# A turned expert loop with an end of its own, in a hybrid decoder trunk with top-2-of-8 experts

## The diff under test

The body of the loop is turned: for every pair after the first it begins with what was the end of the pair before (gather of the pair at hand, transposes and the last two downs of the previous one). After the loop stands an end of its own: no gather and no splits for a pair that does not exist; the last two downs one after the other; h is added in PSUM by matmuls with the identity (`keep`), with the scatter on top; y is scaled and split in halves of 512 columns; the squares and the final multiplies read PSUM, and the last token tile is multiplied and stored in halves. Three loads of units for a missing pair are gone. The weight buffers are six instead of seven, and as 66 is a multiple of 6, their addresses are constants on ScalarE and VectorE.

```diff
--- before.py
+++ after.py
@@ -49,7 +49,7 @@
 CH = FF // 256
 UNIT = 2048
 RAW = 4
-RAW_E = 7
+RAW_E = 6
 HL = 3
 NSEM = 11
 EU = 3 * CH
@@ -57,6 +57,7 @@
 CH2 = 2 * CH
 EU2 = 2 * EU
 PAIR_Y = 3 * CH + 2
+assert EU2 % RAW_E == 0
 AHEAD = 3
 XSCALE = 128.0 ** -0.5
 SPACE = 207 * 1024
@@ -120,6 +121,7 @@
 NNORM = 5
 FIRST_BANKS = (3, 4, 6, 7)
 NEXT_BANKS = (6, 7, 6, 7)
+LAST_BANKS = (slice(6, 8), slice(0, 3, 2))
 
 
 def trunk(nc, x, mem, units, w_dt, w_router, gains, convw, rows, ffn_row, final_row, out):
@@ -151,7 +153,7 @@
         zs = sb("zs", [P, NT, 512])
         cbm = sb("cbm", [P, 2, 2, P])
         xtok = sb("xtok", [P, NT, D])
-        assert at["xtok"] >= at["raw"] + 4 * UNIT * (RAW_E - 1) and RAW_E * UNIT * 4 <= at["xtok"] + 4 * NT * D
+        assert RAW_E * UNIT * 4 <= at["xtok"] - at["raw"]
         whi = sb("whi", [P, HL, UNIT], F32R)
         wlo = sb("wlo", [P, HL, UNIT], F32R)
 
@@ -301,6 +303,7 @@
             ("e_silu", "e_act", "e_turn", "e_hi", "e_lo", "e_yhi", "e_ylo", "e_sc", "e_add"))
         u_turned, u_hi_out, u_lo_out = sem("u_turned"), sem("u_hi_out"), sem("u_lo_out")
         g0_ps, g0_silu, g0_hi, g0_lo = (sem(n) for n in ("g0_ps", "g0_silu", "g0_hi", "g0_lo"))
+        last_down, last_yhi, last_ylo, last_sc = (sem(n) for n in ("last_down", "last_yhi", "last_ylo", "last_sc"))
         final_made, stored = sem("final_made"), sem("stored")
         act_chain, dve_chain, pool_chain = sem("act_chain"), sem("dve_chain"), sem("pool_chain")
 
@@ -387,23 +390,20 @@
                 load(u)
             for u in range(MOE0, MOE0 + NSEM):
                 sp.wait_ge(lo_made, u - RAW_E + 1)
-                if slot_of(u) == RAW_E - 1 and u < MOE0 + RAW_E:
-                    sp.wait_ge(normed, 2 * ((DEPTH - 1) * NNORM + N_MEM) + NT)
                 load(u)
             load_experts(MOE0 + NSEM, NE * EU // NSEM - 1)
 
-            load_again(NUNITS, AHEAD, PASS)
             sp.wait_ge(r_done, 1)
             n_more = sp.value_load(visits_i[0:1, 0:1], min_val=NE // 2 - 1, max_val=NE - 1)
             with sp.If(n_more > NE // 2 - 1):
+                load_again(NUNITS, AHEAD, PASS)
                 load_experts(NUNITS + AHEAD, PASS // NSEM - 1, PASS)
                 rest = NUNITS + AHEAD + PASS - NSEM
                 load_again(rest, NSEM - AHEAD, PASS)
-                load_again(NUNITS + PASS, AHEAD, 2 * PASS)
-            for t in range(NT):
-                sp.wait_ge(final_made, t + 1)
-                sp.dma_start(out[P * t:P * t + P, :], xn[:, t, :]).then_inc(stored, 16)
-            sp.wait_ge(stored, 16 * NT)
+            for n, (t, c) in enumerate(((0, slice(0, D)), (1, slice(0, 512)), (1, slice(512, D)))):
+                sp.wait_ge(final_made, n + 1)
+                sp.dma_start(out[P * t:P * t + P, c], xn[:, t, c]).then_inc(stored, 16)
+            sp.wait_ge(stored, 16 * 3)
 
 
         @block.gpsimd
@@ -830,16 +830,13 @@
 
                     return add if first else m * scale + (scale + add)
 
-                at_slot = [at(EU2, RAW + s) % RAW_E for s in range(RAW_E)]
-                slots = at_slot if first else [act.snap(a) for a in at_slot]
-
                 def split_e(j):
                     act.wait_ge(landed[(MOE0 + j) % NSEM], at(16 * EU2 // NSEM, 16 * ((MOE0 + j) // NSEM + 1)))
                     act.wait_ge(unit_used, at(EU2, MOE0 + j - HL + 1))
 
 
                     act.sem_inc(unit_begun, 1)
-                    act.activation(whi[:, (MOE0 + j) % HL, :], raw_e[:, bass.ds(slots[j % RAW_E], 1), :],
+                    act.activation(whi[:, (MOE0 + j) % HL, :], raw_e[:, (RAW + j) % RAW_E, :],
                                    ACT.Copy).then_inc(hi_made, 1)
 
                 def slots_out(n):
@@ -868,6 +865,17 @@
                         gathered(b + 1, b, FIRST_BANKS[b])
                     hT_out(0)
                     split_e(4)
+                else:
+
+                    for b in range(2):
+                        gathered(at(4, b + 1), b, 6 + b)
+                    hT_out(-1)
+                    split_e(0)
+                    for b in range(2, 4):
+                        gathered(at(4, b + 1), b, 4 + b)
+                    split_e(1)
+                    y_half(at(EU2, MOE0))
+                    split_e(2)
                 for c in range(1 if first else 0, CH2):
                     if c:
                         split_e(3 * c + 2)
@@ -885,19 +893,10 @@
                         y_half(at(EU2, MOE0 + PAIR_Y))
                     if c and 3 * c + 4 < EU2:
                         split_e(3 * c + 4)
-                    if c == CH2 - 1:
-                        for b in range(2):
-                            gathered(at(4, b + 5), b, 6 + b)
-                    hT_out(c)
+                    if c < CH2 - 1:
+                        hT_out(c)
                     if c == 0:
                         split_e(4)
-
-                split_e(EU2)
-                for b in range(2, 4):
-                    gathered(at(4, b + 5), b, 4 + b)
-                split_e(EU2 + 1)
-                y_half(at(EU2, MOE0 + EU2))
-                split_e(EU2 + 2)
 
             pair(0, True)
             act.wait_ge(r_done, 1)
@@ -906,11 +905,17 @@
                 act.activation(silu_one[:, :], one[:, 0:1], ACT.Silu)
                 pair(m, False)
 
+            act.wait_ge(e_turn, n_more * CH2 + CH2)
+            act.activation(hT_hi[:, 1, 0, :], ps[:, 3, 0:256], ACT.Copy).then_inc(e_hi, 1)
+            for a in range(2):
+                act.wait_ge(last_down, a + 1)
+                act.activation(y_hi[:, 512 * a:512 * a + 512], ps[:, 4 + a, :], ACT.Copy,
+                               scale=wslot[:, 0:1]).then_inc(last_yhi, 1)
             i = DEPTH * NNORM
             for t in range(NT):
-                act.wait_ge(e_add, n_more * 8 + (2 * t + 7))
-                act.activation(xn[:, t, :], h[:, t, :], ACT.Square,
-                               accum_out=ss[:, 4 * i + t:4 * i + t + 1]).then_inc(sumsq, 1)
+                act.wait_ge(last_sc, 3 + t)
+                act.activation(junk[:, D * t:D * t + D].rearrange("p (a b) -> p a b", a=2), ps[:, LAST_BANKS[t], :],
+                               ACT.Square, accum_out=ss[:, 4 * i + t:4 * i + t + 1]).then_inc(sumsq, 1)
 
 
         @block.vector
@@ -1397,12 +1402,9 @@
 
                     return add if first else m * scale + (scale + add)
 
-                at_slot = [at(EU2, RAW + s) % RAW_E for s in range(RAW_E)]
-                slots = at_slot if first else [dve.snap(a) for a in at_slot]
-
                 def split_e(j):
                     dve.wait_ge(hi_made, at(EU2, MOE0 + j + 1))
-                    dve.tensor_tensor(out=wlo[:, (MOE0 + j) % HL, :], in0=raw_e[:, bass.ds(slots[j % RAW_E], 1), :],
+                    dve.tensor_tensor(out=wlo[:, (MOE0 + j) % HL, :], in0=raw_e[:, (RAW + j) % RAW_E, :],
                                       in1=whi[:, (MOE0 + j) % HL, :].bitcast(F32),
                                       op=ALU.subtract).then_inc(lo_made, 1)
 
@@ -1428,6 +1430,17 @@
                     split_e(3)
                     hT_out(0)
                     split_e(4)
+                else:
+
+                    for b in range(2):
+                        gathered(at(4, b + 1), b, 6 + b)
+                    hT_out(-1)
+                    split_e(0)
+                    for b in range(2, 4):
+                        gathered(at(4, b + 1), b, 4 + b)
+                    split_e(1)
+                    y_half(at(2, 0))
+                    split_e(2)
                 for c in range(1 if first else 0, CH2):
                     if c:
                         split_e(3 * c + 2)
@@ -1461,26 +1472,28 @@
                         dve.wait_ge(w_ps, at(2, 2))
                         select(lambda v: bass.ds(at(2, v + 2), 1))
 
-                split_e(EU2)
-                for b in range(2, 4):
-                    gathered(at(4, b + 5), b, 4 + b)
-                split_e(EU2 + 1)
-                y_half(at(2, 2))
-                split_e(EU2 + 2)
-
             pair(0, True)
             dve.wait_ge(r_done, 1)
             n_more = dve.value_load(visits_i[0:1, 0:1], min_val=NE // 2 - 1, max_val=NE - 1)
             with dve.Fori(0, n_more) as m:
                 pair(m, False)
-            for i in range(4):
-                add_y(n_more * 8 + (i + 5), i)
+            dve.wait_ge(e_hi, n_more * CH2 + CH2)
+            dve.tensor_tensor(out=hT_lo[:, 1, 0, :], in0=ps[:, 3, 0:256], in1=hT_hi[:, 1, 0, :].bitcast(F32),
+                              op=ALU.subtract).then_inc(e_lo, 1)
+            for a in range(2):
+                c = slice(512 * a, 512 * a + 512)
+                dve.wait_ge(last_yhi, a + 1)
+                dve.scalar_tensor_tensor(y_lo[:, c], ps[:, 4 + a, :], wslot[:, 0:1], y_hi[:, c].bitcast(F32),
+                                         ALU.mult, ALU.subtract).then_inc(last_ylo, 1)
 
             i = DEPTH * NNORM
             dve.wait_ge(frow_in, 16)
```

(81 more changed lines are left out.)

## The computation

```python
def swiglu(u, w_gate, w_up, w_down):                 # D_FF = 2816
    return (jax.nn.silu(u @ w_gate) * (u @ w_up)) @ w_down

def moe_ffn(u, w_router, w_gate, w_up, w_down):      # 8 experts
    logits = (u @ w_router).astype(jnp.float32)
    top_val, top_idx = lax.top_k(logits, TOP_K)      # TOP_K = 2
    top_w = jax.nn.softmax(top_val, axis=-1)
    combine = jnp.sum(jax.nn.one_hot(top_idx, N_EXPERTS) * top_w[..., None], axis=-2)
    out = jnp.zeros_like(u)
    for e in range(N_EXPERTS):
        out = out + combine[..., e:e + 1] * swiglu(u, w_gate[e], w_up[e], w_down[e])
    return out

        h = h + moe_ffn(u, moe_router[j], moe_w_gate[j], moe_w_up[j], moe_w_down[j])
    return rmsnorm(h, final_norm)
```

## Baseline

| | us |
|---|---|
| time before, median of 3 | 1598.98 (1597.94 to 1600.86) |
| the profiled execution, its own time | 1597.5 |
| its span in the trace | 1595.6 |
| TensorE (PE) busy | 1558.8 (98%) |
| VectorE (DVE) busy | 1214.2 (76%) |
| ScalarE (ACT) busy | 1012.4 (63%) |
| share of queue q1 in the time of 16 DMA engines | 67.3% |

### One profiled run, no edit

The page is one execution under the profiler, slowest core; times in us unless marked ns, Lnnn a source line. Parts: engine busy times, 40 slices in busy tenths (PEclk is TensorE's granted clock), DMA queues, the critical chain, the costliest instruction groups (busy, mean ns, idle before and its releaser), DMA issues.

```text
span 1595.6 us, 24337 instructions
## 1 busy us (share of the span) xinstructions
PE 1558.8 (98%) x9120; PEld 1364.7 (86%) x9120; DVE 1214.2 (76%) x1097; ACT 1012.4 (63%) x1011; POOL 80.2 (5%) x80
## 2 busy tenths in 40 slices
PE   8999999999998999999999999999999999999997
PEld 7899999799998899999778888888888888888885
DVE  5596775645445497675788998989989899898997
ACT  5773645544445674645567777777777777777775
POOL 3021100000000112100000000000000000000000
PEclk9999999999999999999999999999999999999998
DMA  7334454355553334456469999899989999899993
GB/s 270 133 125 175 176 190 154 134 185 184 185 185 131 132 133 159 185 187 236 159 235 375 363 362 350 340 374 358 368 326 348 374 353 372 314 352 371 356 372 127
DMA packets 57245, 407.14 MB, mean 255 GB/s; under 512 B 6848, under 2 KB 6976, under 8 KB 8272
## 3 DMA queue, kind: packets, MB, share of 16 engines
q1 hardware_dynamic: 56304, 402.92, 67.3%
q0 software_dynamic: 864, 3.21, 0.6%
HBM read 405.06 MB, written 1.05 MB: 255 GB/s over the span
## 4 chain that ended last, share of the span: by engine, by line
PE 89%; DVE 4%; ACT 4%; issue 2%; POOL 0%; DMA 0%; DVEq 0%; ACTq 0%; POOLq 0%
PE ps L1491 27%; PE ps L1493 27%; PE ps L1492 27%; PE ps L2002 1%; ACT whi L842 1%; DVE wlo L1405 1%; PE ps L1558 1%; PE ps L1719 1%; DVE wlo L924 1%; ACT whi L491 0%; PE ps L1574 0%; PE ps L1635 0%; PE ps L1955 0%; PE ps L1954 0%; PE ps L1781 0%
## 5 line engine op out<-in xcount | busy, mean ns | idle before, releaser
L1405 DVE TENSOR_TENSOR wlo<-raw_e,whi 128x2048 fp32r<-128x2048 f32 x264 | 604.3, 2291 | 76.4 <-ACT whi L842 68.5
L842 ACT ACTIVATE whi<-raw_e 128x2048 fp32r (+1 forms) x264 | 504.9, 1914 | 52.4 <-PE ps L1493 39.0
L924 DVE TENSOR_TENSOR wlo<-raw,whi 128x2048 fp32r<-128x2048 f32 x114 | 271.3, 2386 | 126.1 <-ACT whi L491 125.8
L491 ACT ACTIVATE whi<-raw 128x2048 fp32r<-128x2048 f32 x114 | 218.0, 1915 | 111.7 <-PE ps L1493 110.8
L1491 PE MATMUL ps<-whi,xn_r 128*128 128x512 f32 x696 | 278.4, 400 | 1.8 <-issue 1.5
L1493 PE MATMUL ps<-wlo,xn_r 128*128 128x512 f32 x696 | 272.2, 391 | 0.0
L1491 PE MATMUL ps<-u_hi,whi 128*128 128x256 f32 x944 | 270.2, 286 | 1.8 <-DVE u_lo L960 1.3
L1492 PE MATMUL ps<-whi,o_both 128*128 128x512 f32 x696 | 271.3, 390 | 0.0
L1492 PE MATMUL ps<-u_hi,wlo 128*128 128x256 f32 x944 | 267.4, 283 | 0.0
L1493 PE MATMUL ps<-u_lo,whi 128*128 128x256 f32 x944 | 267.3, 283 | 0.0
L1491 PEld LDWEIGHTS ps<-u_hi,whi 128*128 128x128 f32 x944 | 181.3, 192 | 8.0 <-issue 5.4
(11 more groups left out here) (319 smaller groups left out, 2037.0 us busy)
## 6 DMA issues: line engine op xcount, KB each, us to landing
raw_e<-units SPq DMA_DIRECT2D x267, 1024.0 KB, 5.7
raw<-units SPq DMA_DIRECT2D x115, 1024.0 KB, 4.8
xtok<-mem POOLq DMA_DIRECT2D x2, 1024.0 KB, 5.3
h<-x SPq DMA_DIRECT2D x2, 512.0 KB, 3.9
out<-xn SPq DMA_DIRECT2D x2, 512.0 KB, 2.6
xc<-ffn_row POOLq DMA_DIRECT2D x1, 512.0 KB, 4.3
xc<-final_row POOLq DMA_DIRECT2D x1, 512.0 KB, 4.9
wdt<-w_dt SPq DMA_DIRECT2D x1, 64.0 KB, 3.9
```

The costliest lines, as they stand in the source:

```text
L491: act.activation(whi[:, u % HL, :], raw_at(u), ACT.Copy).then_inc(hi_made, 1)
L842: act.activation(whi[:, (MOE0 + j) % HL, :], raw_e[:, bass.ds(slots[j % RAW_E], 1), :], ACT.Copy).then_inc(hi_made, 1)
L924: dve.tensor_tensor(out=wlo[:, u % HL, :], in0=raw_at(u), in1=whi[:, u % HL, :].bitcast(F32), op=ALU.subtract).then_inc(lo_made, 1)
L1405: dve.tensor_tensor(out=wlo[:, (MOE0 + j) % HL, :], in0=raw_e[:, bass.ds(slots[j % RAW_E], 1), :], in1=whi[:, (MOE0 + j) % HL, :].bitcast( ...
```

## Expected

TensorE was taken to bound the steady expert loop, so only the end counted: 14.6 us against 22.5, a stated gain of 7.7 us, less 0.3 for seams, giving 1591.5 us, range 1588.8 to 1595.5.

## Measured

The edit hardly moved the run time (-0.20%).

| | us | ratio to before, 95% interval |
|---|---|---|
| before, median of 18 | 1599.06 (1597.21 to 1600.95) | |
| changed, median of 18 | 1596.16 (1593.23 to 1598.75) | 0.9980 (0.9974 to 0.9987) |
| changed, the profiled execution | 1597.61, span 1595.9 | |

What follows compares the result with a forecast made beforehand.

Steps and rivals of the forecast that it cites:

- the seams of the loop: Where the turned loop's passes meet: 0.3 us taken off the 7.7 us gain.
- the new end: From 1570.1 us to VectorE's last multiplies: 14.6 us, against 22.5 before; the last store stays about 3 us.
- the addition of h on TensorE: At the end: four float32 matmuls, about 0.5 us each, two hidden behind the transposed split and two behind y.
- the squares and the root: At the end, after y's scatter: squares and GpSimd's root take 2.4 us, ahead of VectorE's multiplies.
- Leaving out the missing pair's gather: At the end: two gathers go, about 1.9 us each, one before the transpose, one just ahead of the last down.
- a split of VectorE's in front of y: At the end, after the last down: VectorE first splits a unit nobody uses, within 3.4 us until the scatter.
- the part of the change inside the loop: Expert loop: the turn, constant addresses and fewer register sums find no wait to remove; one weight buffer less should not show.
- The way to a slower kernel, one buffer less: Expert loop: transfers fall behind, TensorE waits some 0.1 us for each of 264 units, 1618 us; slower given 0.05.

## Afterwards

### Why the prediction was wrong

It said 1591.5 us (1588.8 to 1595.5), and 1596.16 was measured; the direction was right and the size was not. Two terms were mis-sized: the seams of the loop, put at 0.3 us, lost 4.1, because of where ScalarE now jumps back, and the new end, put at 14.6 us, took 15.4. These 3.8 and 0.8 us make up the whole miss. The forecast's own sum is a little loose: 22.5 less 14.6 is 7.9 and not 7.7, and 7.4 off 1598.98 is 1591.6.

**The end: right in kind, 0.8 us too short.** It was put at 14.6 us from the last gate and up matmul to VectorE's last multiply, where the kernel before took 22.5. It takes 15.4. The term that was mis-sized is the addition of h on TensorE, four float32 matmuls of 512 columns with the identity, put at 0.5 us each and hidden. Two of them are four records in 1.88 us, the last 0.59 long, so the records start 0.43 us apart and a matmul costs 0.86 us, where the float32r matmuls around them start 0.23 us apart. The prediction hid two of them behind the transposed split (ScalarE's and VectorE's split of the last chunk's h) and two behind y, and neither pair fits. The first two outlast the split: with the ending of before behind the turned loop, the last down starts 1.40 us after the transposes (1578.04 to 1579.44); in the changed kernel its second matmul stands at 1582.28, so its first ran from about 1582.05, 1.94 us after them (1580.11). The other two outlast the first half of y, whose low part is ready at 1585.10, and its scatter follows them from 1586.10, so that the second half's, ready at 1586.45, starts at 1587.43. These delays of 0.4 us over the prediction's term and of 1.0 us are partly made good by the squares and the root, which took 1.9 us where 2.4 had been put. The estimate came from two matmuls elsewhere in the kernel that took 1.08 us together; they fill 64 partitions each, one the lower and one the upper half of the same bank, and the likely reason, which no run here tests, is that they ran beside each other.

The Trainium skill, page "FP8 and Floating Point Precision", section "TensorE Precision Notes", says that true float32 takes four passes through the array. The trace agrees: 0.86 us against 0.226, which is how far apart the float32r ones start, is 3.8 times.

**Leaving out the missing pair's gather: right.** The prediction took out two gathers of 1.9 us each and a split of VectorE's in front of y. With the turned loop and the old ending, the end took 18.0 us instead of 22.5: the gathers make 3.8 of that, and the split has what is left, 0.7. The halves and the sum in PSUM added 2.6 us. Part of that is the clock: from 1584 to 1588 us TensorE's granted clock was 1.00 in the changed kernel and 0.57 with the old ending, where it had stood idle for 2.62 us ahead of the scatter.

**The loop: wrong, and this is the main cause.** The prediction said that the part of the change inside the loop neither wins nor costs, with 0.3 us taken off for seams. It lost 4.1 us there. TensorE, busy for 154.45 of 155.00 us in the middle of the loop, was read as saturated, so that nothing could be won; from the same numbers it follows that any delay of the engines behind it that exceeds their slack is lost in full, and this side was not priced for a jump. The turn puts ScalarE's jump back to the loop's start between its last Silu of one pair and its copy of the next pair's gathered tokens out of PSUM. Nothing is queued on ScalarE there, and it stands idle for 4.5 us at each of the two jumps; TensorE, which waits for those copies before it can write the second half of the gather, stands idle for 1.6 us and loses 2.0 us a jump. Where the jump stood before, almost 3 us of work (the copy of y and a split) were already handed to ScalarE, at most 0.4 us of idle time was seen, and nobody waited for what came next. Two runs show that this is the cause. The kernel before with six buffers took 1598.92 us, and with ScalarE's loop turned in addition, and no other engine's, 1603.59 us. In the changed kernel with ScalarE's jump moved back, the distance on TensorE from the first gather to the last gate and up matmul fell from 774.9 to 770.5 us (770.8 in the kernel before) and the time to 1593.10 us.

What fills the jump's time is shown in part. From ScalarE's branch to the first instruction behind it 4.7 and 4.8 us pass in the changed kernel, and 2.8 and 3.0 us in the kernel before, where the branch came with work in hand. So the new place doesn't only uncover the jump, it also makes it 1.7 to 1.9 us longer, and why is not known. In the changed kernel, from 1183.5 to 1187.9 us, inside the first idle stretch, one packet of a queue for instructions is in flight:

```profile
...
q14 instruction: 1, 0.01, 0.4%
...
```

It starts at 1186.2 us, 1.6 ahead of the first instruction behind the jump. At the other jump and at both of the kernel before such a packet starts 1.5 us ahead of that instruction, so what makes one jump longer than the other passes before its packet starts.

The Trainium skill, page "Runtime: NRT & Kernel Launch", section "Instruction fetch mechanics", says that a taken branch whose target lies outside the pages held forces a fetch by DMA before execution goes on. The trace fits this: the packet is there, the loop's first entry, which is no jump, costs ScalarE only 0.5 us of idle time, and both jumps cost 4.5. That the fetch fills all of the 4.5 us is not shown. VectorE, which jumps at the same seam at 1183.5, has its next instruction 0.4 us later; why it and TensorE show no such stretch stays open.

**The way to a slower kernel, one buffer less: did not come.** The prediction had priced it at 1618 us, with transfers falling behind. With six buffers alone the kernel took 1598.92 us, ratio 0.9998 (0.9989 to 1.0007).

**The range** stood on the sum of the end alone: the 3.8 us of the seams and the 0.8 of the end added to 1591.5 give 1596.1, outside it, and with either one alone the time would have been inside.

### What to carry to other kernels

A loop's jump back is time of its engine that counts nowhere as busy: look in the timeline for the idle stretch marked as issue behind it, and put it where that engine has work queued and where nobody waits for its next result. Each engine's loop may turn at another point, since only semaphores tie them together; here moving ScalarE's alone won another 3.1 us by the medians (1596.16 to 1593.10; the two ratios' intervals overlap) and 4.4 us by the traces, more than the change itself. Where one engine is saturated, "nothing can be won here" does not mean "nothing can be lost": price the slack of each engine that the change delays.

### What the runs showed of the hardware

- ScalarE stands idle for 4.5 to 5.0 us at a jump back to the start of a long loop body when nothing is queued, and for at most 0.5 us when almost 3 us of work were handed over ahead of it. From the branch to the first instruction behind it the one takes 4.7 to 5.3 us, the other 2.8 to 3.1.
- Float32 matmuls of 512 columns with 128 output partitions cost 0.86 us each, against 0.23 for float32r.
- With TensorE fed without a gap, its granted clock from 1584 to 1588 us was 1.00 in the changed kernel, where the kernel before, after 3.46 us of idle time ahead of the scatter, ran these 4 us at 0.50: scatter matmuls started 0.43 us apart there and 0.23 here. The rows of this window, before and changed:

```profile
...
1584.00:1588.00 4.00, 3.46 (x8) 2.10 (x8) 3.28 (x4) 1.04 (x2) 0.00 (x0) 0.50 0.00 0
...
```

```profile
...
1584.00:1588.00 4.00, 4.00 (x16) 2.61 (x15) 1.50 (x2) 1.00 (x2) 0.00 (x0) 1.00 0.00 0
...
```
